# Seven-product scheme for FFN gate and up blocks and mixer gates in an eight-core encoder layer

**Profile.** One profiled execution on the slowest core, in us unless ns is written; L12 is line 12 of the kernel. 1 busy time (PEld: TensorE's weight loads), 2 busy tenths in 40 slices (PEclk: granted clock), 3 DMA queues, 4 the chain that ended last, 5 costly groups with the idle time before them and its releaser, 6 DMA issues.

```text
span 3603.7 us, 47048 instructions; the slowest of 8 cores (3598.8 to 3603.7 us)
## 1 busy us (share of the span) xinstructions
PE 3479.2 (97%) x17046; PEld 1628.6 (45%) x17046; DVE 1218.6 (34%) x2006; ACT 800.0 (22%) x1564; POOL 818.2 (23%) x941
## 2 busy tenths in 40 slices
PE   5899999999899999999999999999989999999998
PEld 2345444444344444444454444444434444444445
DVE  4555333326211111211577643332442121121124
ACT  4255211135300000000233631112461000000014
POOL 2421100012422022112454110001232202211223
PEclk8899999999999999999999999999999999999999
DMA  7444544473444444444666344447434444445443
GB/s 182 71 71 76 107 77 76 76 158 53 66 77 76 77 77 77 73 80 77 132 147 133 60 87 76 76 77 146 66 52 76 75 77 77 77 77 97 77 75 109
DMA packets 107793, 315.20 MB, mean 87 GB/s; under 512 B 12464, under 2 KB 21040, under 8 KB 107568
## 3 DMA queue, kind: packets, MB, share of 16 engines
q0 software_dynamic: 72000, 256.02, 43.1%
q1 hardware_dynamic: 35568, 56.19, 5.4%
HBM read 551.36 MB, written 16.78 MB: 158 GB/s over the span
## 4 chain that ended last, share of the span: by engine, by line
PE 92%; ACT 2%; DVE 2%; issue 1%; DMA 1%; POOL 1%; SPq 1%; DVEq 0%; ACTq 0%; POOLq 0%
PE ps L328 91%; ACT arena L343 2%; DVE arena L346 1%; POOL arena L346 1%; DMA arena<-xT 1%; PE ps L331 1%; SPq L369 1%; DMA arena<-wp 0%; DVE arena L357 0%; DVE arena L350 0%; ACT L343 0%; DVE arena L354 0%; DVEq L144 0%; ACTq L144 0%; POOL arena L369 0%
## 5 line engine op out<-in xcount | busy, mean ns | idle before, releaser
L328 PE MATMUL ps<-arena 128*128 128x512 bf16 (+3 forms) x16550 | 3457.2, 371 | 109.7 <-DVE arena L346 35.9
L328 PEld LDWEIGHTS ps<-arena 128*128 128x128 bf16 x16550 | 1599.5, 98 | 1949.7 <-issue 182.0
L346 DVE TENSOR_TENSOR arena<-ps,arena 128x512 f32<-128x512 f32 (+6 forms) x1324 | 829.1, 656 | 2163.3 <-PE ps L328 1204.6
L343 ACT ACTIVATE arena<-arena 128x512 f32<-128x512 f32 (+7 forms) x1140 | 661.6, 623 | 2561.0 <-DVE arena L346 2332.7
L369 POOL DMA_DIRECT2D arena<-wp x496 | 272.0, 549 | 2270.0 <-PE ps L328 2068.4
L346 POOL TENSOR_TENSOR arena<-arena 128x512 f32<-128x512 f32 (+3 forms) x437 | 545.1, 1257 | 508.5 <-ACT arena L343 365.4
L346 DVE TENSOR_TENSOR arena<-arena 128x512 f32<-128x512 f32 (+3 forms) x295 | 172.5, 588 | 140.2 <-POOL arena L346 49.1
L343 ACT ACTIVATE arena<-ps 128x1024 bf16<-128x1024 bf16 (+3 forms) x114 | 82.9, 768 | 42.1 <-PE ps L328 35.6
L343 ACT ACTIVATE arena<-ps,arena 128x256 f32<-128x256 f32 (+4 forms) x107 | 50.5, 491 | 156.1 <-PE ps L328 101.4
L350 DVE TENSOR_SCALAR arena<-arena 128x4 f32<-128x4 f32 (+3 forms) x157 | 64.2, 446 | 28.1 <-DMA arena<-xT 21.7
L354 DVE SCALAR_TENSOR_TENSOR arena<-arena 128x1024 f32<-128x1024 f32 (+1 forms) x48 | 61.5, 1295 | 24.0 <-ACT arena L343 22.1
(11 more groups left out here) (8 smaller groups left out, 6.1 us busy)
## 6 DMA issues: line engine op xcount, KB each, us to landing
arena<-wp POOLq DMA_DIRECT2D x400, 512.0 KB, 5.4
arena<-xT SPq DMA_DIRECT2D x128, 256.0 KB, 11.4
arena<-wp POOLq DMA_DIRECT2D x64, 480.0 KB, 5.0
arena<-wp POOLq DMA_DIRECT2D x32, 448.0 KB, 9.0
outT<-arena SPq DMA_DIRECT2D x48, 256.0 KB, 3.6
outT<-arena SPq DMA_DIRECT2D x32, 128.0 KB, 2.4
arena<-cs SPq DMA_DIRECT2D x4, 576.0 KB, 7.5
arena<-memT SPq DMA_DIRECT2D x16, 128.0 KB, 3.5
```

The source lines that it names most:

```text
L328: pr.add("pe", lambda e: e.matmul(out, lhsT, rhs, start=start, stop=stop), reads=[lhsT, rhs], writes=[out])
L343: pr.add("act", lambda e: e.activation(out, in_, func, **kw), reads=rd, writes=wr)
L346: pr.add(eng, lambda e: e.tensor_tensor(out, in0, in1, op), reads=[in0, in1], writes=[out])
```

**Old kernel.**

| | before |
|---|---|
| time, median of 3 runs (lowest to highest) | 3610.93 us (3606.9 to 3991.22) |
| profiled execution: own time / span of the slowest core | 3604.82 us / 3603.7 us |
| PE busy / granted clock, mean of the slowest core | 3479.2 us (97%) / 0.987 |
| DVE / ACT / POOL busy | 1218.6 (34%) / 800.0 (22%) / 818.2 us (23%) |
| DMA, weights queue: share of 16 engines | 43.1% |
| chain that ended last, PE's share | 92% |

**Computes.**

```python
D_MODEL = 2048; BATCH = 8; SEQ = 2048; D_FF = 5632   # inputs float32
def reference(x, mem, ...):
    h = rms_norm(x, g_mix[l])
    z = h @ w_in[l]                       # 2048 -> 8704
    q, k, v, cu, cb, cc, gl = jnp.split(z, IN_SPLITS, axis=-1)
    y_attn = windowed_gqa_sink(rope(q), rope(k), v, sink[l]) @ w_attn_out[l]
    y_conv = (cb * short_conv_centred(cc * cu, conv_w[l])) @ w_conv_out[l]
    g_a, g_c = jnp.split(jax.nn.sigmoid(gl + b_gate[l]), 2, axis=-1)   # gl: 4096 wide
    x = x + (g_a * y_attn + g_c * y_conv) @ w_o[l]
    x = x + memory_cross_attention(rms_norm(x, g_cross[l]), rms_norm(mem, g_mem[l]), ...)
    hf = rms_norm(x, g_ffn[l])
    x = x + (jax.nn.silu(hf @ w_gate[l]) * (hf @ w_up[l])) @ w_down[l]
    return rms_norm(x, g_final)
```

**Modification.** The gate and up blocks from block 4 on, and the mixer's gate blocks from 2 on, are computed in pairs of blocks (256 output channels) by Strassen's scheme (in Winograd's form): the 2x2 parts are the two halves of the contraction by two blocks on the weights' side, and the two halves of the contraction by two token halves on the activations' side. Seven products of 8 matmuls each take the place of eight. VectorE (DVE) makes the four weight sums of each pair, and once per stage the sums of the activations, which are first multiplied by `rstd` in place. DVE and POOL combine the products into four outputs. The FFN goes in five groups, with two more passes of 16 down blocks. `mix` reads its gates' factors from already normalised activations, x is fetched for the residual wholly in `out_proj`, and the prefetch of the next pass's x begins after the last group's gate and up blocks. At the start the second half of x and the halo are no longer held behind weight loads, heads 0 and 1 of q come later, and some sums move from POOL to DVE.

```diff
-FGROUPS = (15, 15, 14)
+FGROUPS = (8, 8, 8, 10, 10)
...
+    def normalise(hf, lo, hi):
+        for k in range(lo, hi):
+            tt(hT[:, hf, k, :], hT[:, hf, k, :], rstd[:, hf, :], ALU.mult)
+
+    def token_sums(Ts, lo, hi):
+        t1, t2, t4 = Ts
+        for k in range(lo, hi):
+            tt(t1[k], hTs[1][k], hTs[0][k], ALU.subtract)
+            tt(t2[k], hTs[1][8 + k], t1[k], ALU.subtract)
+            tt(t4[k], hTs[0][8 + k], t2[k], ALU.subtract)
+
+    def token_sums_last(lo, hi):
+        for k in range(lo, hi):
+            tt(hT[:, 1, k, :], hT[:, 1, 8 + k, :], hT[:, 1, k, :], ALU.subtract)
+
+    pairn = [0]
+
+    def pair_load(key0, key1):
+        w0 = wF(key0); w1 = wF(key1)
+        s1, s2, s4 = wsum[pairn[0] % 2]
+        pairn[0] += 1
+        return w0, w1, s1, s2, s4
+
+    def pair_sums(pw):
+        w0, w1, s1, s2, s4 = pw
+        tt(s1, w1[:, 0:8, :], w1[:, 8:16, :], ALU.add)
+        tt(s2, s1, w0[:, 0:8, :], ALU.subtract)
+        tt(w1[:, 0:8, :], w0[:, 0:8, :], w1[:, 0:8, :], ALU.subtract)
+        tt(s4, w0[:, 8:16, :], s2, ALU.subtract)
+
+    def pair_products(pw, Ts, tmp, outs, done, between):
+        w0, w1, s1, s2, s4 = pw
+        t1, t2, t4 = Ts
+        c1, p5, u = tmp
+
+        def part(w, rhs):
+            b = balloc()
+            for k in range(8):
+                mm(bank(b), w[:, k, :], rhs[k], k == 0, k == 7)
+            return b
+
+        b = part(w0[:, 0:8, :], hTs[0][0:8])
+        act(c1, bank(b), AF.Copy)
+        bfree(b)
+        b = part(s1, t1)
+        act(p5, bank(b), AF.Copy)
+        bfree(b)
+        b = part(s2, t2)
+        tt(u, bank(b), c1, ALU.add)
+        bfree(b)
+        b = part(w1[:, 0:8, :], hTs[1][0:8])
+        tt(outs[2], bank(b), u, ALU.add)
+        bfree(b)
+        tt(outs[1], u, p5, ALU.add, "pool")
+        tt(outs[3], outs[2], p5, ALU.add, "pool")
+        b = part(w0[:, 8:16, :], hTs[0][8:16])
+        wfree()
+        tt(outs[0], bank(b), c1, ALU.add)
+        bfree(b)
+        between()
+        done(3, outs[3])
+        done(0, outs[0])
+        b = part(s4, hTs[1][8:16])
+        tt(outs[1], bank(b), outs[1], ALU.add)
+        bfree(b)
+        done(1, outs[1])
+        b = part(w1[:, 8:16, :], t4)
+        wfree()
+        tt(outs[2], bank(b), outs[2], ALU.add)
+        bfree(b)
+        done(2, outs[2])
+
...
         for j in range(8):
             sl = j % 2
+            split = j == 7
+            if split:
+                ws = [wF(("in", m + j)) for m in (12, 28, 20)]
...
+                normalise(0, 0, 4)
...
     def mix(it):
-        for c in range(8, 16):
-            x_in(it, 0, c)
-        for c in range(16):
-            b = proj2(wF(("in", 36 + c)), hk)
-            wfree()
-            for hf in range(2):
-                tt(ga[:, hf, :], bank(b[hf]), rstd[:, hf, :], ALU.mult)
-                bfree(b[hf])
-                act(ga[:, hf, :], ga[:, hf, :], AF.Sigmoid, bias=bgate[:, c:c + 1])
-            b = proj2(wF(("in", 52 + c)), hk)
-            wfree()
-            for hf in range(2):
-                tt(gc[:, hf, :], bank(b[hf]), rstd[:, hf, :], ALU.mult)
-                bfree(b[hf])
-                act(gc[:, hf, :], gc[:, hf, :], AF.Sigmoid, bias=bgate[:, 16 + c:17 + c])
+        def gate(i, c, hf, src):
+            act(gates[:, i, :], src, AF.Sigmoid, bias=bgate[:, c:c + 1])
+
+        def gate_now(w, i, c, hf):
+            b = proj(w, hk(hf))
+            gate(i, c, hf, bank(b))
+            bfree(b)
+
+        def gated_products(c, free=True):
             w = wF(("ac", c))
             ba = proj2(w, lambda hf: lambda k: qT[k // 4][:, 4 * hf:4 * hf + 4, k % 4, :], KC=8, k0=0)
             bc = proj2(w, lambda hf: lambda k: ycT[:, k, hf * HW:(hf + 1) * HW], KC=8, k0=8)
+            if free:
+                wfree()
+            return c, ba, bc
+
+        def gated(g, hfs=(0, 1)):
+            c, ba, bc = g
+            for hf in hfs:
+                i = 2 * (c % 2) + hf
+                ga = gates[:, i, :]; gc = gates[:, 4 + i, :]
+                tt(ga, bank(ba[hf]), ga, ALU.mult)
+                bfree(ba[hf])
+                tt(gc, bank(bc[hf]), gc, ALU.mult)
+                bfree(bc[hf])
+                tt(mT[:, hf, c, :], gc, ga, ALU.add)
+
+        tmp = [xr[:, i, :] for i in range(3)]
+        ws = [wF(("in", m + c)) for c in range(2) for m in (36, 52)]
+        for i, w in enumerate(ws):
+            gate_now(w, 4 * (i % 2) + 2 * (i // 2), 16 * (i % 2) + i // 2, 0)
+            normalise(1, 4 * i, 4 * i + 4)
+        g = gated_products(0, False)
+        gated(g, (0,))
+        for i, w in enumerate(ws):
+            gate_now(w, 4 * (i % 2) + 2 * (i // 2) + 1, 16 * (i % 2) + i // 2, 1)
             wfree()
-            for hf in range(2):
-                tt(ya[:, hf, :], bank(ba[hf]), ga[:, hf, :], ALU.mult)
-                bfree(ba[hf])
-            for hf in range(2):
-                tt(gc[:, hf, :], bank(bc[hf]), gc[:, hf, :], ALU.mult)
-                bfree(bc[hf])
-                tt(mT[:, hf, c, :], gc[:, hf, :], ya[:, hf, :], ALU.add)
+            if i == 1:
+                gated(g, (1,))
+            token_sums(mixT, 2 * i, 2 * i + 2)
+        wfree()
+        token_sums_last(0, 8)
+        g = gated_products(1)
+        pw = pair_load(("in", 38), ("in", 39))
+        pair_sums(pw)
+        gated(g)
+        for c in range(2, 16, 2):
+            nxt = []
+
+            def next_b():
+                nxt.append(pair_load(("in", 52 + c), ("in", 53 + c)))
+                pair_sums(nxt[0])
+
+            outs = [gates[:, i, :] for i in range(4)]
+            pair_products(pw, mixT, tmp, outs, lambda i, src: gate(i, c + i // 2, i % 2, src), next_b)
+            outs = [gates[:, 4 + i, :] for i in range(4)]
+            pair_products(nxt[0], mixT, tmp, outs, lambda i, src: gate(4 + i, 16 + c + i // 2, i % 2, src), lambda: None)
+            g = gated_products(c)
+            gated(g)
+            g = gated_products(c + 1)
+            if c + 2 < 16:
+                pw = pair_load(("in", 38 + c), ("in", 39 + c))
+                pair_sums(pw)
+            gated(g)
 
     def out_proj(it):
         for c in range(16):
             for hf in range(2):
-                if hf == 1 or c < 8:
-                    x_in(it, hf, c)
+                x_in(it, hf, c)
...
+        def first_blocks():
+            s0 = [gate_half(bs0[2 * j], 0) for j in range(2)]
+            bs1 = []
+            for q in range(4):
+                bs1.append(proj(ffn_ws[q], hk(1)))
+                wfree()
+                normalise(0, 4 * q, 4 * q + 4)
+                if q == 1:
+                    finish(sts[1].accs(), rstd[:, 1, :])
+                    for j in range(2):
+                        up_half(s0[j], bs0[2 * j + 1], j, 0)
+            s1 = [gate_half(bs1[2 * j], 1) for j in range(2)]
+            ws = [wF((kind, j)) for j in (2, 3) for kind in ("gate", "up")]
+            for hf in range(2):
+                for i, w in enumerate(ws):
+                    j = i // 2
+                    b = proj(w, hk(hf))
+                    if hf == 1:
+                        wfree()
+                    if i % 2 == 0:
+                        act(xr[:, 2 * j + hf, :], bank(b), AF.Silu)
+                        bfree(b)
+                    else:
+                        up_half(xr[:, 2 * j + hf, :], b, 2 + j, hf)
+                    if hf == 0:
+                        if i == 0:
+                            for jj in range(2):
+                                up_half(s1[jj], bs1[2 * jj + 1], jj, 1)
+                        normalise(1, 4 * i, 4 * i + 4)
+                    else:
+                        token_sums(ffnT, 2 * i, 2 * i + 2)
+            token_sums_last(0, 8)
+
+        def gate_done(i, src):
+            act(xr[:, i, :], src, AF.Silu)
+
+        g_outs = [xr[:, i, :] for i in range(4)]
+        u_outs = [ffn_tmp[0], ffn_tmp[2], ffn_tmp[3], ffn_tmp[1]]
+
+        def pair(f):
+            pw = pair_load(("gate", f), ("gate", f + 1))
+            pair_sums(pw)
+            return pw
+
         cache = []
+        pw = None
         for fg, nb in enumerate(FGROUPS):
             f0 = FSTART[fg]
             j0 = 0
             final = fg + 1 == len(FGROUPS)
+            if fg == 0:
+                first_blocks()
+                j0 = 4
+                pw = pair(4)
+            for jj in range(j0, nb, 2):
+                f = f0 + jj
+                nxt = []
+
+                def next_up():
+                    nxt.append(pair_load(("up", f), ("up", f + 1)))
+                    pair_sums(nxt[0])
+
+                def next_gate():
+                    if jj + 2 < nb:
+                        nxt.append(pair(f + 2))
+
+                def up_done(i, src):
+                    tt(aT[:, jj + i // 2, i % 2, :], src, xr[:, i, :], ALU.mult)
+
+                pair_products(pw, ffnT, ffn_tmp[0:3], g_outs, gate_done, next_up)
```

(167 more changed lines are left out.)

162 lines of the change are left out of this document (59 added, 103 removed).

**Predicted.** The prediction took PE to bound the kernel where the change acts: 3611 us less 187 us of matmuls gives 3424, plus about 18 us of costs, mainly at the seams, gives 3442 us, between 3408 and 3495.

**Outcome.** New time over old: 0.9559, so faster.

| | before | after |
|---|---|---|
| executions compared | 3606.9, 3610.6, 3610.9 us | 3449.6, 3450.5, 3451.0 us |
| ratio, 95% interval | | 0.9559, 0.9537 to 0.9581 |
| profiled execution: own time / slowest core's span | 3604.8 / 3603.7 us | 3449.6 / 3448.5 us |
| VectorE busy | 1218.6 us (34%) | 1910.6 us (55%) |

The kernel became 4.4% faster, 155.2 us between the two profiled spans.

The account below looks back on a forecast made before the run.

Parts of the forecast that it names:

- The 187 us of matmuls: Both passes, FFN and mixer pairs: 864 matmuls fewer, all on the path, at 0.216 us each, saving 187 us.
- DVE keeps up inside the pairs: Gate and up pairs: DVE's work takes 20.6 of 24.2 us for both, and eight banks cover its delays.
- may move by some us either way: Kernel start, where one wait for weights lasts 13.6 us: the change may shift it by some us, faster or slower.
- 18 us of costs at the seams: Stage entries, first pass's last group and start: costs on the path of together about 18 us.
- the waits at the four entries: Where activations are normalised and summed while PE runs the first blocks: 3 to 6 us of waiting at each entry.
- DVE additions under a busy PE: FFN's two more rounds of down blocks: they bring no matmuls, only DVE additions while PE is busy.
- a few us in the first pass's last group: Beside a down block, DVE's 5.7 us exceeds PE's 4.3; banks hide most, a few us stay.
- The way to a slower kernel: All 108 pairs: sums late in DVE's order, PE waiting some 2.5 us in each, 3694 us; slower had chance 0.02.

**Why the prediction was right.**

The forecast was 3442 us within 3408 to 3495; the kernel runs in 3450. The main cause was the one named: Strassen's scheme takes 864 of the 128x512 matmuls off a PE that bounds the kernel. With eight ordinary products in place of seven, and all else of the change kept, the kernel took 3617.4 us against 3450, so the scheme alone is worth 168 us, and the rest of the change together makes it 9 us slower. That the sum came to within 8 us is luck: two of its terms were wrong, and in opposite directions.

**The 187 us of matmuls.** Right. PE takes a matmul every 0.2158 us with the scheme (2780 weight loads in 600 us), as without it. In the two mixers the scheme gave the full 24.2 us each; in the two FFNs 55 and 62 of 69 us.

**DVE keeps up inside the pairs.** Right, with more room than forecast. The prediction put 20.6 us of DVE's work on the 24.2 us of a gate and an up pair, pricing a weight sum at 1.28 us after a float32 operation of the same size. It takes 0.68 us in the median, the operations on PSUM 0.69, and the products of an up pair 0.69 in place of 0.84, which makes 15.1 us of the 24.2; DVE is busy 51% of the FFN (306.6 of 600 us). The Trainium skill, page "VectorE: DVE Perf Modes", section "The perf-mode tier table (the rule you actually need)", gives `tensor_tensor` twice the rate on bf16 in SBUF and the plain rate on float32 and on operands in PSUM. The trace agrees, 684 ns for 1024 elements of bf16 beside 691 for 512 of float32 with one operand in PSUM.

**A start that "may move by some us either way".** This step failed: it gained 25 to 28 us. With the old start put back into the changed kernel the time rose to 3474.3 us, all of it ahead of the first conv operation (191.4 us in place of 163.1). The prediction looked at one wait of 13.6 us, which is still there with 13.1, and not at the stretch. PE had waited 33.5 us for weights and 14.2 for DVE's tensor operations up to there, and had run at a clock of 0.86; afterwards it waited 18.4 and 5.1 us and ran at 0.95. Which part of the new start did this isn't shown, since the run put all of it back at once.

**18 us of costs at the seams**, the places where the stages meet. This step failed too, by a factor of three. From the first conv operation to PE's last group of matmuls the profiled execution got 130 us shorter, where the matmuls alone make 186: 56 us were given back. What was mis-sized is not the waits at the four entries where the activations are normalised and summed. They were put at 3 to 6 us each; 5.35 us came at both FFNs, 5.24 at the second mixer and none at the first, 15.9 in all. Too small were the five groups, at a few us, and the clock, at nothing.
- The five groups: 31 us by themselves, measured by giving only them to the kernel before (3638.1 us). The prediction took them as "DVE additions under a busy PE" beside a few us in the first pass's last group. It had the right row there, DVE's 5.7 us against PE's 4.3 for a block, but let the banks hide it. The block took DVE 6.6 us (two blocks in 13.2 us), because casts stood still behind POOL's additions. The kernel before had the same pattern, two blocks in 13.2 us, but its blocks gave PE 6.0 us of work. Over the 11 blocks that carry casts DVE falls behind by about 25 us now and by about 6 then; both are estimates from these numbers. With POOL's additions left out no cast took over 0.49 us, but the kernel took 3445.5 us and PE's waits in the group stayed at 13.0 us (12.4 before that), because x then came too late from memory. With two casts beside each block in place of three the time stayed too (3448.0 us), and the waits moved behind the group. Nor did the prediction see the end, where PE waits 7.2 us for POOL's last sum and had waited 1.1.
- The scheme itself gives back 14 us in the first FFN stretch and 7 in the second. In both there is a wait of 5.35 us at the entry for its sums, with a low clock behind it; with the weight sums put ahead of the last activation sums the wait is 2.67 us. In the first the last group's waits are longer too, 12.4 us in place of 7.3 with eight products; why isn't shown.
- Normalising in place at the second pass's mixer: a wait of 5.24 us, which is also there with eight products, in a stretch that these made 10.0 us longer. No run leaves the normalising out. The trace shows it: 9.9 us of normalising stand in DVE's order ahead of the operation that PE waits for. The first pass has the same order and no such wait; there PE has the memory's last two value blocks to do in between.
- PE's clock. The prediction priced waits alone. Between 940 and 950 us, around the wait of 5.35 us at the first FFN's entry, the granted clock is 0.66 in the mean; in the 4.7 us behind the wait it is 0.53, nearly all at the lower level of 1.2 GHz, and from 950 us on it is full again. In the first pass's last group it is 0.91 over 56 us.

These parts come from different runs and don't add up to 56 exactly. The five groups alone made the two FFN stretches 18.7 and 11.0 us longer, but with all of the change except the scheme they are only 17.6 and 8.4 us longer than before. So the longer waits for sums of squares at the FFN's entries, 7.3 and 5.1 us in place of 5.7 and 0.9 with seven products and with eight, cost nothing that shows in the sum.

**The way to a slower kernel**, the weight sums late in DVE's order by 2.5 us in every pair, did not occur: 600 us of the FFN hold 2780 weight loads with the sums and without them.

**What to carry to other kernels.**

Where PE is busy 97% of the time and its step is steady, matmuls taken out come back nearly in full (here 168 of 186 us), provided that the other engines' work per block fits into PE's. Count the rest of a change at the places where the stages meet, and there count DVE, POOL and memory each against the time of one block. Making blocks shorter (here 14 to 10 steps of contraction) looks free and can cost much (31 us here): work that is tied to a block and not to the matmuls then exceeds it. When a wait is taken away, look for the next limit right behind it before giving it a price, and price a wait of PE together with the lower clock after it.

**What the runs showed of the hardware.**

- A float32 to bf16 cast of 128x512 on DVE takes 0.47 us alone and up to 4.08 us while POOL adds float32 tiles in SBUF; without those additions the longest of 26 was 0.489 us. (The kernel before has this too: its longest took 4.07 us.) The Trainium skill, page "SBUF — State Buffer", section "SBUF: two separate sides", says that VectorE in a two-port mode and GpSimd exclude one another for a whole instruction. The trace agrees on the exclusion, but one cast stood for 3.6 us through three POOL additions in a row (1720.00 to 1723.72 us), not for one of 1.27 us.
- A wait of PE of 5.35 us came with a granted clock of 0.66 over the 10 us around it; a wait of 2.67 us came with 0.83 in the same window of the kernel that makes its weight sums first.
